# Sample unit of a hybrid decoder layer: both output halves on 64 array columns each, a 128x512 residual, and a new order for the last unit

### What is the reference?

```python
D_MODEL = 1024; BATCH = 8; SEQ = 2048; DEC_BATCH = 128; DEC_SEQ = 4; D_FF = 2816
def _layer(x, ...):
    h = _rmsnorm(x, g_mix)
    u, q, k, v, og, zr, ga, gb = jnp.split(h @ w_in, IN_SPLIT_IDX, axis=-1)
    pool_out, new_buf = _pool_mix(u, pool_buf, ...)
    y_a = pool_out @ w_pool_proj
    ...
    o, new_S = _gla(qh, kh, vh, loga, gla_S, seg_lens)
    o = o * lax.rsqrt(jnp.mean(o * o, axis=-1, keepdims=True) + EPS) * g_gla_norm
    o = o * jax.nn.silu(og.reshape(B, T, GLA_HEADS, GLA_DV))
    y_b = o.reshape(B, T, GLA_WIDTH) @ w_gla_proj
    merged = jax.nn.sigmoid(ga) * y_a + jax.nn.sigmoid(gb) * y_b
    x = x + merged @ w_out
    h2 = _rmsnorm(x, g_ffn)
    gate, up = jnp.split(h2 @ w_ffn_in, 2, axis=-1)
    x = x + (jax.nn.silu(gate) * up) @ w_ffn_out
    return x, new_buf, new_S
# final RMSNorm with g_final over prompt rows and sample rows
```

### What was edited?

For unit S, the products og, op and dn are each done as one step. The two halves of the 512 (og: 256) weight columns go to array columns 0 to 63 and 64 to 127, matmul by matmul in turn, with the same stationary tile for both, and the result is one PSUM bank with 128 partitions: rows 0 to 63 hold the first half of the features, rows 64 to 127 the second. The residual of S is kept as 128 x 512 (`xS`), loaded anew in that form; its gains (`gS`) take the other half of that buffer. The sum of squares of a sample row is now in two partitions, and two small DMAs exchange them (`exchange`), for the second norm and for the final norm; the transposes of S into feature layout are two DMAs each in place of one. In the down products of a group both slabs are held while S is done, after the first half's units. For the last unit of pass 1, the final scaling of unit 6 (`ff`) stands ahead of the last quarter instead of behind the last unit's output, and the store of the last 384 columns is issued by SyncE instead of ScalarE. The diff, cut to its core:

```diff
@@ -382,8 +382,11 @@
             add(('sin',))
         order = list(range(8)) + (['S'] if has_s else [])
         for i, u in enumerate(order):
-            add(('o', p, u, 0, j0))
-            add(('o', p, u, 1, j1))
+            if u == 'S':
+                add(('oS', j0, j1))
+            else:
+                add(('o', p, u, 0, j0))
+                add(('o', p, u, 1, j1))
             add(('n2s', p, u))
             if i:
                 add(('n2a', p, order[i - 1]))
...
@@ -446,16 +449,20 @@
                         for j in subs[k][2]:
                             drop(j)
             if not last:
+                if nf == 8:
+                    jd = [take(p, 'f', fslab), take(p, 'f', fslab + 1)]
+                    fslab += 2
+                else:
+                    jd = [take(p, 'g', 0), take(p, 'g', 1)]
                 for half in range(2):
-                    if nf == 8:
-                        j = take(p, 'f', fslab)
-                        fslab += 1
-                    else:
-                        j = take(p, 'g', half)
-                    for u in order:
-                        add(('dn', (p, gi, half, u, 0), 512, j))
+                    for u in range(8):
+                        add(('dn', (p, gi, half, u, 0), 512, jd[half]))
                         tick()
-                    drop(j)
+                    if has_s and half == 0:
+                        add(('dS', gi, *jd))
+                        tick()
+                        tick()
+                    drop(jd[half])
                 continue
             after = []
             if has_s:
...
@@ -468,6 +475,12 @@
             j1 = take(p, 'f', fslab + 1)
             wait = []
             for u in order:
+                if u == 'S':
+                    add(('dS', gi, j0, j1))
+                    add(('fs', p, u))
+                    add(('ff', p, wait.pop(0)))
+                    wait.append(u)
+                    continue
                 add(('dn', (p, gi, 0, u, 0), 512, j0))
                 if p == 1 and u == order[-1]:
                     add(('fq', 0, 0, 512))
...
@@ -494,7 +508,8 @@
                 wait.append(u)
             if p == 1:
                 add(('fw', order[-1]))
-            add(('ff', p, wait.pop(0)))
+            else:
+                add(('ff', p, wait.pop(0)))
             drop(j0)
             drop(j1)
     return out
...
@@ -625,7 +640,8 @@
     vTM = bfv(R3, 0, 9 * 512).rearrange("p (u n) -> p u n", u=9)
     G2 = bfv(R3, 9216, 9 * 512).rearrange("p (u n) -> p u n", u=9)
     hb3 = [bfv(R3, k * 2048, 1024) for k in range(8)]
-    hbS = bfv(R3, 8 * 2048, 1024)
+    hbS = bfv(R3, 8 * 2048, 512)
+    xS, gS = xres[:, 8, 0:512], xres[:, 8, 512:1024]
     xg = f32v(R3, 0, 1024)
     xe = [(gfin_bc if g < 2 else gffn_bc)[:, (g % 2) * 304:(g % 2 + 1) * 304].rearrange("p (s t) -> p s t", s=16) for g in range(4)]
     wzv = wz[:, :].rearrange("p (k n) -> p k n", k=8)
...
@@ -704,6 +717,15 @@
             out = bank(key, freed)[0:r, 0:n]
             for k in range(K):
                 ins = e.matmul(out, lhsT=src[:, k, c0:c0 + r], rhs=rk(k), start=(k == 0), stop=(k == K - 1))
+            return ins
+
+        def sample(key, freed, r0, r1, src, K, n=512):
+
+            out = bank(key, freed)
+            for k in range(K):
+                for hf, rk in enumerate((r0, r1)):
+                    ins = e.matmul(out[64 * hf:64 * hf + 64, 0:n], lhsT=src[:, k, SC:SC + NS], rhs=rk(k),
+                                   start=(k == 0), stop=(k == K - 1))
             return ins
 
         for s in steps:
...
@@ -790,7 +812,10 @@
             elif what == 'og':
                 p, u, j = s[1:4]
                 slab(j, ('og', p, u))
-                ins = token(('og', p, u), ('ogE', p, u), lambda k: w8(j)[:, k, :], hT, u)
+                if u == 'S':
+                    ins = sample(('og', p, u), ('ogE', p, u), lambda k: w8(j)[:, k, 0:256], lambda k: w8(j)[:, k, 256:512], hT, 8, 256)
+                else:
+                    ins = token(('og', p, u), ('ogE', p, u), lambda k: w8(j)[:, k, :], hT, u)
                 ins.then_inc(*up('og_mm', 'og', p, u))
             elif what == 'qk':
                 p, blk, c, j = s[1:]
...
@@ -876,9 +901,9 @@
                 if u == 'S':
                     e.wait_ge(*at('oTs'))
                     bo = bank(('oS',), ('ob', 0, 'S'), 6)
-                    for h in range(4):
-                        ins = e.matmul(bo[0:NS, h * 128:(h + 1) * 128], lhsT=sqb[:, h * NS:(h + 1) * NS],
-                                       rhs=cs[:, C_ID:C_ID + 128], start=True, stop=True)
+                    for h in (0, 2, 1, 3):
+                        ins = e.matmul(bo[64 * (h // 2):64 * (h // 2) + 64, (h % 2) * 128:(h % 2 + 1) * 128],
+                                       lhsT=sqb[:, h * NS:(h + 1) * NS], rhs=cs[:, C_ID:C_ID + 128], start=True, stop=True)
                     ins.then_inc(*up('out_mm', 'oS'))
             elif what == 'g1':
                 key, j = s[1:3]
...
@@ -911,6 +938,12 @@
                         e.wait_ge(*at('mg', p, 'b', 1, blk, 3))
                 ins = token(('op', p, u, half), ('x2', p, u, half), lambda k: w8(j)[:, k, :], merged, u)
                 ins.then_inc(*up('outproj_mm', 'op', p, u, half))
+            elif what == 'oS':
+                j0, j1 = s[1:]
+                slab(j0, ('op', 0, 'S'))
+                slab(j1, ('op', 0, 'S'))
+                ins = sample(('op', 0, 'S'), ('x2', 0, 'S'), lambda k: w8(j0)[:, k, :], lambda k: w8(j1)[:, k, :], merged, 8)
+                ins.then_inc(*up('outproj_mm', 'op', 0, 'S'))
             elif what in ('fg', 'fu'):
                 key, j, w0, _ = s[1:]
                 p, gi, f, blk = key
...
@@ -931,6 +966,17 @@
                         e.wait_ge(*at('act', p, gi, nf - 1, blk))
                 ins = token(('dn',) + key, ('xd',) + key, lambda k: w[:, k, n0:n0 + n], actb, u, K=nf, n=n)
                 ins.then_inc(*up('down_mm', 'dn', *key))
+            elif what == 'dS':
+                gi, j0, j1 = s[1:]
+                nf = FF_GROUPS[gi][1]
+                w0, w1 = [ring[j % NRING][:, 0:nf * 512].rearrange("p (k n) -> p k n", k=nf) for j in (j0, j1)]
+                slab(j0, ('dS', gi))
+                slab(j1, ('dS', gi))
+                for blk in blocks_of(0, 'S'):
+                    if once('act', 0, gi, blk):
+                        e.wait_ge(*at('act', 0, gi, nf - 1, blk))
+                ins = sample(('dS', gi), ('xdS', gi), lambda k: w0[:, k, :], lambda k: w1[:, k, :], actb, nf)
+                ins.then_inc(*up('down_mm', 'dS', gi))
             elif what == 'smp2':
                 c = s[1]
                 e.wait_ge(*at('smp1', c))
...
@@ -1119,15 +1168,18 @@
                 e.activation(out=sgt[si][:, 0:n], in_=ps('fg', *key)[:, 0:n], func=AF.Silu).then_inc(*up('silu', 'silu', *key))
             elif what == 'fs':
                 p, u = s[1:]
-                c0, r, us = mcol(u)
                 if (p, u) == (0, 0):
                     e.wait_ge(*at('stored', 6))
                     e.wait_ge(*at('stored', 7))
                 if sq_last['key']:
                     e.wait_ge(*at(*sq_last['key']))
                 sq_last['key'] = ('sq', 'fin', p, u)
-                e.wait_ge(*at('xd', p, 2, 1, u, 0))
-                square(junk, xres[0:r, us, :], r, us, 'fin', p, u)
+                if u == 'S':
+                    e.wait_ge(*at('xdS', 2))
+                    square(junk[:, 0:512], xS, 128, 8, 'fin', 0, 'S')
+                else:
+                    e.wait_ge(*at('xd', p, 2, 1, u, 0))
+                    square(junk, xres[:, u, :], 128, u, 'fin', p, u)
             elif what == 'fq':
                 k, c0, n = s[1:]
                 key = [('xd', 1, 2, 0, 7, 0), ('xd', 1, 2, 1, 7, 0), ('xd', 1, 2, 1, 7, 256)][k]
...
@@ -1141,8 +1193,6 @@
                 e.wait_ge(*at('last_r'))
                 e.wait_ge(*at('xg', 2))
                 e.activation(out=yb, in_=yb, func=AF.Copy, scale=stat[:, 16:17]).then_inc(*up('last_y', 'yb'))
-                e.wait_ge(*at('yb'))
-                e.dma_start(out=y_p[1920:2048, 640:1024], in_=yb).then_inc(*up('d_yb', 'd_yb', by=16))
 
 
     def vector_engine(e):
...
@@ -1303,27 +1353,29 @@
                                                in1=pk[:, c * 128:(c + 1) * 128], op0=ALU.mult, op1=ALU.add).then_inc(*up('state', 'Sf', p, u))
             elif what == 'sR':
                 p, u = s[1:]
-                c0, r, us = mcol(u)
+                nh = 2 if u == 'S' else 4
                 i = UNITS[p].index(u)
-                col = gst[:, (i % 2) * 8:(i % 2) * 8 + 4]
+                col = gst[:, (i % 2) * 8:(i % 2) * 8 + nh]
                 e.wait_ge(*at('hsq', p, u))
                 if unit_before(p, u, 2):
                     e.wait_ge(*at('ob', *unit_before(p, u, 2)))
-                e.tensor_reduce(out=col[0:r, :], in_=sqb[0:r, :].rearrange("p (h v) -> p h v", h=4), op=ALU.add,
```

(114 more changed lines are left out.)

20 lines of the change are left out of this document (12 added, 8 removed).

### What did one profiled run look like?

One profiled execution on the slowest core, in us unless ns is written; L12 is line 12 of the kernel. 1 busy time (PEld: TensorE's weight loads), 2 busy tenths in 40 slices (PEclk: granted clock), 3 DMA queues, 4 the chain that ended last, 5 costly groups with the idle time before them and its releaser, 6 DMA issues.

```text
span 900.3 us, 14544 instructions; the slowest of 8 cores (896.3 to 900.3 us)
## 1 busy us (share of the span) xinstructions
PE 870.9 (97%) x4831; PEld 445.8 (50%) x4893; DVE 429.0 (48%) x707; ACT 261.2 (29%) x519; POOL 132.8 (15%) x249
## 2 busy tenths in 40 slices
PE   5899899999999999999999999999999999999996
PEld 2434566664564566456644444444444444444443
DVE  4575665656435322432267665565651422231246
ACT  4563433223222122012235524332231011101123
POOL 5444212002100000100022001120110000000011
PEclk9999999999999999999999999999999999999999
DMA  8964561639808814842694993353762834252503
GB/s 202 218 132 75 86 136 30 96 72 200 146 34 159 193 21 98 158 99 55 121 195 145 218 199 71 59 101 41 135 106 59 146 77 84 48 102 48 94 31 156
DMA packets 56331, 100.15 MB, mean 111 GB/s; under 512 B 40370, under 2 KB 41010, under 8 KB 49092
## 3 DMA queue, kind: packets, MB, share of 16 engines
q0 software_dynamic: 10768, 66.72, 41.9%
q1 hardware_dynamic: 45348, 32.32, 14.0%
q10 hardware_dynamic: 144, 0.20, 0.1%
HBM read 139.33 MB, written 11.53 MB: 168 GB/s over the span
## 4 chain that ended last, share of the span: by engine, by line
PE 89%; DMA 3%; DVE 2%; issue 2%; ACT 1%; POOL 1%; DVEq 0%; ACTq 0%; POOLq 0%
PE ps L698 56%; PE ps L706 30%; DMA xres<-xp 2%; DMA ring<-w_f 1%; POOL gst L1430 1%; PE ps L857 0%; DVE ofb L1325 0%; PE ps L787 0%; DVE gst L1312 0%; PE ps L824 0%; PE ps L776 0%; PE ps L847 0%; ACT sqb L1081 0%; PE ps L940 0%; PE ps L858 0%
## 5 line engine op out<-in xcount | busy, mean ns | idle before, releaser
L698 PE MATMUL ps<-hT,ring 128*128 128x512 bf16 (+3 forms) x2694 | 501.6, 342 | 4.2 <-DVE R L1345 1.5
L698 PEld LDWEIGHTS ps<-hT,ring 128*128 128x128 bf16 x2720 | 260.2, 98 | 227.5 <-issue 8.3
L706 PE MATMUL ps<-ring,R 128*128 128x512 bf16 (+2 forms) x1007 | 221.5, 378 | 1.2 <-issue 0.2
L1391 DVE TENSOR_TENSOR R<-ps,sgt 128x364 bf16<-128x364 f32 (+2 forms) x110 | 65.6, 597 | 234.3 <-PE ps L698 226.7
L706 PEld LDWEIGHTS ps<-ring,R 128*128 128x128 bf16 (+1 forms) x1028 | 100.2, 99 | 120.3 <-issue 4.5
L1119 ACT ACTIVATE sgt<-ps 128x364 f32<-128x364 f32 (+2 forms) x110 | 57.4, 521 | 314.5 <-PE ps L698 314.5
L1400 DVE TENSOR_TENSOR xres<-xres,ps 128x512 f32<-128x512 f32 (+2 forms) x103 | 69.7, 680 | 67.3 <-PE ps L706 67.1
L1088 ACT ACTIVATE sgt<-ps 128x364 f32<-128x364 f32 (+2 forms) x80 | 41.7, 521 | 102.0 <-PE ps L698 71.3
L698 PE MATMUL ps<-R,ring 128*128 128x364 bf16 (+2 forms) x314 | 69.1, 341 | 1.5 <-ACT R L1049 0.6
L951 ACT ACTIVATE R<-xres 128x1024 bf16<-128x1024 f32 (+2 forms) x42 | 44.3, 1055 | 82.8 <-DVE xres L1355 43.5
L1452 POOL DMA_DIRECT2D ring<-w_f x34 | 18.7, 549 | 293.0 <-PE ps L698 193.8
(11 more groups left out here) (135 smaller groups left out, 490.3 us busy)
## 6 DMA issues: line engine op xcount, KB each, us to landing
ring<-w_f POOLq DMA_DIRECT2D x30, 1024.0 KB, 11.4
ring<-w_a POOLq DMA_DIRECT2D x23, 1024.0 KB, 11.6
y_p<-xres SPq DMA_DIRECT2D x15, 512.0 KB, 2.8
xres<-xp POOLq DMA_DIRECT2D x8, 512.0 KB, 12.5
R<-xp SPq DMA_DIRECT2D x8, 512.0 KB, 6.6
xres<-xp SPq DMA_DIRECT2D x8, 512.0 KB, 27.9
ring<-w_f POOLq DMA_DIRECT2D x4, 768.0 KB, 12.2
R<-sgla SPq DMA_DIRECT2D x2, 1024.0 KB, 11.4
```

Source lines behind the costliest of these rows:

```text
L698: ins = e.matmul(out, lhsT=wk(k), rhs=src[:, k, c0:c0 + n], start=(k == 0), stop=(k == K - 1))
L706: ins = e.matmul(out, lhsT=src[:, k, c0:c0 + r], rhs=rk(k), start=(k == 0), stop=(k == K - 1))
L1391: e.tensor_tensor(out=actb[:, f, c0:c0 + n], in0=ps('fu', *key)[:, 0:n], in1=sgt[si][:, 0:n], op=ALU.mult).then_inc(*up('act', 'act', *key))
```

### What were the times without the change?

| what | value |
|---|---|
| time, median of 3 (lowest, highest) | 901.58 us (900.51, 939.85) |
| profiled execution, its own time | 902.21 us |
| span of its slowest core (all cores) | 900.3 us (896.3 to 900.3) |
| granted TensorE clock, all cores | 0.996 to 0.998 |
| DVE / ACT / POOL busy | 429.0 / 261.2 / 132.8 us |
| DMA moved by the core | 100.15 MB, mean 111 GB/s |
| chain that ended last, share of PE | 89% |

### Did it help?

Change in run time: -1.1%.

| | before | after |
|---|---|---|
| time, median of all four runs | 902.34 us | 891.73 us |
| time, median of the fast runs | 901.58 us | 891.73 us |
| ratio, 95% interval | | 0.989 (0.9877 to 0.9902) |
| span of the slowest core (all cores) | 900.3 us (896.3 to 900.3) | 889.6 us (887.1 to 889.6) |
| busy PE, slowest core | 870.9 us | 864.2 us |

One of the four runs of the kernel before (939.85 us) was in the chip's slower state, so every median from here on, for every kernel, is that of the fast runs alone, and every ratio compares fast runs with fast runs.

What follows compares the result with a forecast made beforehand. TensorE, busy 97% of the span, was taken to bound the kernel wherever the change acts. 901.6 - 7.5 (overlapped products) - 0.8 (earlier end) + 0.5 (exchanges and slab releases) = 893.8 us, range 891.5 to 898.5.

Steps and rivals of the forecast that it cites:

- this term: Sample unit's og, op and down products: halves on different array columns run side by side, 7.5 us less in all.
- the rival: Posed for the experiments: gain comes from steps around the matmuls, 128x512 residual and norms, fewer VectorE steps and waits.
- the exchanges and slab releases: Sample norms' two DMA exchanges and later weight slab releases: charged 0.5 us together.
- some 10 us of free banks: During the second norm's wait, TensorE can fill eight banks of 8 matmuls, about 10 us, before needing VectorE.
- The end: Unit 6 scaled earlier, during the wait for the power; last store issued from SyncE at about 896: 0.8 us sooner.
- The other side: Exchanges land late behind weight slabs, VectorE stalls past 10 us twice, small waits eat the gain: about 904 us.
- The case without overlap: If the sample unit's 64-column pairs do not overlap at all, the time stays near 900 us.

### Why was the prediction right, and where it was off?

**The kernel became 10 us faster because the two halves of the sample unit's products run side by side on the two halves of the array.** The prediction took from the page that TensorE, 97% busy, sets the time, and from 16 matmuls on four groups of 32 array columns in 1.05 us that two groups of 64 would also overlap. With both halves put on the same 64 columns, all else unchanged, the kernel took 899.2 us; in the same set of runs the kernel before took 901.3 us, and a kernel that keeps the overlap, its halves in turns of four matmuls, 891.7 us. So 7.6 us of the roughly 10 go with the overlap. Sixty matmuls of 512 columns were busy 13.7 us on the same columns and 7.2 us on different ones. The forecast for this term was 7.5 us; the stages of one undisturbed core give 7.3. And TensorE did set the time: in the stage with the sample's output projection and down products it never waits for another engine or a DMA, and that stage has one and the same length on all eight cores, 302.19 us before and 295.06 us after.

The Trainium skill, page "TensorEngine Tiling (Array Packing)", section "Overview", states a speedup of up to 2 where a small dimension of the product is at most 64. This trace agrees: 13.7 over 7.2 is 1.9.

**Sum and size.** The forecast was 893.8 us, the measured time 891.7 us: right in direction and inside the range, close to its lower bound of 891.5, and 2.1 us high. Two terms were off, one that was left out and one that was charged for nothing.

*Left out: 1.5 us in the stages around the products.* With both halves on the same columns, so without the overlap of the two halves, the stage before the first output projection was still 0.9 us shorter than in the kernel before (157.3 against 158.2 us) and the next 0.7 us shorter (301.5 against 302.2). The prediction's sum had no term for either.

In the first, the sample's fp32 products with the identity, which also alternate between the array halves now, take 0.66 us in the kernel after in place of 1.09. TensorE's wait behind VectorE's masking step (`attm`), a little later, is 1.0 in place of 1.5 us: together the 0.9. Core 0 before, from the timeline:

```profile
91.94 1.09 PE L880 MATMUL ps<-cs,sqb 128*64 128x128 f32 x8
...
93.13 0.59 ACT L1081 ACTIVATE sqb<-ps 64x512 f32<-64x512 f32 x1 [1.32 <-PE ps L880]
...
93.82 0.68 DVE L1312 TENSOR_REDUCE gst<-sqb 64x4 f32<-64x512 f32 x1 [1.01 <-ACT sqb L1081]
```

and after:

```profile
91.41 0.66 PE L905 MATMUL ps<-cs,sqb 128*64 128x128 f32 x8
...
92.18 0.38 ACT L1127 ACTIVATE sqb<-ps 128x256 f32<-128x256 f32 x1 [0.90 <-PE ps L905]
...
92.66 0.42 DVE L1362 TENSOR_REDUCE gst<-sqb 128x2 f32<-128x256 f32 x1 [0.38 <-ACT sqb L1127]
```

The shorter wait is a gain of the new layout and not of the overlap. The square on ScalarE and the sum on VectorE stand between the identity products and the masking step. With 256 elements on each of 128 partitions in place of 512 on 64 they take 0.38 and 0.42 us in place of 0.59 and 0.68, and the masking step starts 0.93 us behind the products in place of 1.39. So the rival, fewer and shorter steps around the products, is real at this one place and worth about 0.45 us. No run changed it alone.

The 0.7 was not isolated by a run either, but the traces account for most of it. Where TensorE goes from products on all 128 columns to products on 64, or back, the two matmuls start 0.31 us apart in place of 0.22. Core 0 after: the last matmul of the first row starts 0.38 us before its end at 222.10, so at 221.72, and the first of the sample at 222.03:

```profile
217.62 4.48 PE L719 MATMUL ps<-ring,R 128*128 128x512 bf16 x20
222.03 1.92 PE L727 MATMUL ps<-ring,R 128*64 128x512 bf16 x16
```

The sample's op and down products now come in 4 spells in place of 6, and one of the 4 runs straight into other products on 64 columns, the state products with `kdm`. That saves six changes of form of 28 in this stage, at about 0.09 us each; so an estimate from these numbers is 0.6 of the 0.7 us. The Trainium skill, page "TensorEngine Tiling (Array Packing)", section "Tiling Modes", states that a change of tiling mode drains the engine. The trace agrees as far as it goes: each change costs time, 0.09 us here.

*Charged, not paid: 0.5 us for the exchanges and slab releases.* Without both exchanges the kernel took 891.2 us, the same as with them in the same set of runs. The wait exists, 2.7 us on VectorE for the second norm, but the reasoning of the prediction, that TensorE has some 10 us of free banks ahead of it, covered it whole; the extra charge had no row behind it. The later release of the weight slabs was not undone by a run. In the stage where slabs are held longer TensorE waits for none of them, so it cost nothing there. With the 1.5 us taken off and the 0.5 us not charged, the prediction's sum is 891.8 us. With the 1.5 us taken off and the 0.5 us not charged, the prediction's sum is 891.8 us.

**The end: about the right amount, by another way.** The prediction had the end 0.8 us sooner because the last store would be issued sooner. With the scaling of unit 6 and the engine of the last store put back as they were, the stretch from the last product to the end was 9.0 us on the mean of the cores, against 8.5 us: 0.5 us. The kernels before and after have 9.0 and 8.4 us there. But the last store is issued no earlier, counted from the last product (5.54 us against 5.38). The unit 6 scaling, moved ahead, ran while GpSimd summed the last norm, and that step took 1.64 us in place of 0.30; the power started 0.9 us later. The gain is in the landing of the store that was moved: 192 KB issued by ScalarE landed 4.2 us after its issue, and was the last to land; issued by SyncE it took 2.4 us. That the amount comes near the forecast is luck: the early scaling, which was to bring the gain, made the path to the last store longer. What the store's move alone would give was not run; an estimate from the kernel before, where unit 6's store landed at 8.1 us and the moved one at 8.7, is 0.6 us.

**The other side.** A time of 904 us was to come from exchanges landing late behind weight slabs. They landed in 1.7 to 2.1 us, and TensorE did not wait for what came of them. The case without overlap was put near 900 us and was 899.2 us when made.

**What the slowest core adds.** The undisturbed core gained 9.4 us, the medians of the metric 9.5 and 9.9 us in two sets of runs. Single cores of either kernel lie up to 4 us above the others in the same run, and the metric takes the slowest. The traces show two reasons, and no run ties either of them to the change. On four of the eight cores, in each kernel, TensorE waits once or twice in pass 1 for a weight slab, 0.3 to 1.4 us each. And on the slowest core of the kernel before, the granted clock stood at half, 1.2 GHz, for 3.4 us in the first stage, behind an idle stretch of TensorE of 1.85 us; that stage took 40.2 us there and 37.2 to 37.7 us on the six cores without it. Part of the 2.1 us miss can be that.

### What carries over to other kernels?

Where an operand's columns fill at most half the array and TensorE sets the time, put two independent products on the two halves and expect close to half the streaming time. Count only the columns of those products, here 68 matmuls of some 4,900, and read the gain in advance from a group that already shares the array. Gather such products into few spells, since each change between 128 and 64 columns cost about 0.09 us here. Look, too, at the steps of the other engines that TensorE waits for: the half-length square and sum of the new layout gave 0.45 us that the sum had left out. Before an experiment is called an undoing, check in its trace that the effect is gone: changing the order removed only half of the overlap, changing the columns removed it. Before a VectorE step is moved into a gap, look whether a GpSimd step of the critical path runs in the same gap: here it took 1.64 us in place of 0.30.

### What did the runs show of the hardware?

- A matmul can start on idle array columns while up to three that stand before it in order wait for theirs. With one half after the other, 16 matmuls of 512 columns took 2.81 us; in turns of one 1.92, in turns of four 1.94, on the same columns 3.64. Starts in order would give about 3.4 us for the first and 3.0 us for turns of four. The Trainium skill, page "TensorE: Matmul & The Clock Gate", section "The mechanism", states that matmuls start and end strictly in program order. These lengths do not fit that for matmuls on different columns, and the measurement decides.
- From a matmul on 128 columns to one on 64 or back, the starts lie 0.31 us apart, against 0.22 us within a run of matmuls of 512 columns.
- A GpSimd step of one column took 1.64 us beside a VectorE step of 1.28 us, and 0.30 us without. The Trainium skill, page "SBUF — State Buffer", section "Summary: rules for kernel authors", has the second of the two to issue blocked until the first is done when VectorE has two SBUF inputs and the GpSimd step reads SBUF. The trace agrees: the VectorE step started first, by 0.06 us, and the GpSimd step ended about 0.4 us behind it. With the VectorE step put back the GpSimd step took 0.30 us again, on all eight cores.
- The exchange of a column of 64 values between the partition halves took 1.7 to 2.1 us from issue to landing while weights were streaming in (median 1.8).
- The same 192 KB store landed 4.0 to 4.2 us after the start of its issue on ScalarE and 2.3 to 2.8 us after that on SyncE, over all eight cores; with ScalarE's issue put back it was 4.0 to 4.5 us again. The issuing instruction itself took 1.5 to 1.8 us on ScalarE and 0.4 to 1.0 us on SyncE, so about 1 us of the difference is there. Why is open: no run changed the queue alone.
